# A hybrid decoder layer on eight cores: warm-up, widths, c_nat and row 0, and w_uq loaded ahead of the convolution's second parts

## The chip, the cores and the metric

The kernel runs on the 8 cores of one Trainium2 chip. Each core computes 64 of the 512 output positions, with no exchange between cores. The metric is the device time in microseconds of the slowest core. Engines are called by the names of the profile: PE is TensorE's matmul and PEld its weight load, DVE is VectorE, ACT is ScalarE, POOL is GpSimd, SP is SyncE, which issues the loads.

## The reference

One decoder layer: latent attention and a gated short convolution beside each other, then PEER, a mixer that looks up 16 of 16384 experts for each position and head. Cut to what matters:

```python
hn = rms_norm(h, norm1_g)
c_q, c_kv, k_rope, b_gate, c_gate, u = split(hn @ w_in)
attn = mla_attention(c_q, c_kv, k_rope, ...)     # q = rms_norm(c_q) @ w_uq; scores, softmax, values
conv = b_gate * causal_depthwise_conv3(c_gate * u)
h = h + concat(rms_norm(attn), rms_norm(conv)) @ w_out
# PEER, on x2 = rms_norm(h):
q = x2 @ w_query                                 # 8 heads, two sides of 128
v1, i1 = top_k(q[side 0] @ keys1.T, 16); v2, i2 = top_k(q[side 1] @ keys2.T, 16)
best, flat = top_k(v1[:, None] + v2[None, :], 16)
expert = i1[flat // 16] * 128 + i2[flat % 16]
h = h + sum_k softmax(best)_k * gelu(u[expert_k] . x2) * v[expert_k]
y = rms_norm(h, final_g)
```

## The kernel before

Everything is float32 (a few operands float32r). Each engine runs a list written by hand; semaphores join them. A core first computes the key-value projections of all 528 positions (they are cheap) and the rest for its own 64 positions plus a halo of 2.

**Loads.** SP issues the weights in one written order: the eight slices of x and `w_first` in turn, constants, then the convolution weights `w_conv[n]` in four parts each (`load_conv(n, h)`; part h holds k = 2h and 2h+1), with `w_uq`, `w_uk` and `limit` behind the first two parts of n = 0 and 1, then the rest, `w_uv`, `w_out[1]`. `w_out[0]`, `keys` and `wq[0]` wait for `kv_done` and `q_done`; `wq[1..3]` wait until the convolution's matmuls are done (`gates_done`).

**TensorE.** `WARM_UP` matmuls on a tile of zeros come first. Then the first projections: for each of eight k, a matmul for c_q (64 output rows, 256 columns), one for the last key tile (64 rows, 160 columns), and four for the key tiles (128 rows, 160 columns), with x as the loaded weights. A matmul in float32 shows as two passes (rows) in the trace. Behind it, the short attention steps (transposes, `w_uq`, `w_uk`, scores) wait for ScalarE or VectorE again and again; between them stand fillers: `conv_cu(ks)`, which multiplies x by `w_conv[0]` and `w_conv[1]` for some k, and `conv_b(ks)` for `w_conv[2]`. The two matmuls of a k in `conv_cu` write different halves of the output rows. Then, for four pairs of heads, the latent values: five matmuls with `c_nat` as the loaded weights over 128 columns of `pT` (`lat_done`), which ScalarE copies to `o_lat` (`lat_ready`), then `out_conv`, `out_attention`, and `search(p)` for the pairs of PEER heads: query, transposes and key scores.

**PEER.** The 128 partitions hold 64 positions of two heads, and there are 64 rows: 4 pairs of heads by 16 experts. `choose(p)` on VectorE takes the top 8 of each side, of their 64 sums the top 8, and from these the expert numbers (`look_up`, which increments `chosen`); then the second 8. For each row n, POOL issues an indirect DMA that gathers 128 expert rows of 8 KB (1.05 MB) into one of 14 slots of `ring`. Row 0 of a part waits for `chosen`; from row 14 on, POOL waits for `v_added`, until TensorE has used the slot. VectorE takes the dots of a row, in groups of 8, ScalarE the gelu and the scaled diagonal `w_diag`, TensorE adds the rows. On VectorE, choose(1) stands ahead of the dots of the first group.

Of the kernel before, what the change touches and what calls it, by code (L numbers as in the profile page):

```python
# [19 lines left out]
T = 512  # L20
# [25 lines left out]
WARM_UP = 2  # L46
# [45 lines left out]
def build_program(nc):  # L92
# [19 lines left out]
    with ctx:  # L112
# [106 lines left out]
        def bank(i, half):  # L219
            return Q[i][:, 512 * half:512 * half + 512]  # L220
# [15 lines left out]
        def sem(name):  # L236
            return ctx.enter_context(nc.semaphore(name))
# [42 lines left out]
        chosen, gate_exp = sem("chosen"), sem("gate_exp")  # L280
# [10 lines left out]
        def _(sp):  # L291
# [42 lines left out]
        def _(pe):  # L334
# [15 lines left out]
            for k in range(KD):  # L350
                pe.wait_ge(x_ready, k + 1)
                pe.wait_ge(wfirst_loaded[k], 16)
                last = mm(bank(1, 0)[0:TOK, 0:QL], x[:, k, HALO:OWN], w_first[:, k, 0:QL], k == 0, k == KD - 1)
                if k == KD - 1:
                    last.then_inc(cq_done, 1)
                mm(bank(2, 1)[MT:128, 0:KVL + ROPE], x[:, k, T:XPAD], w_first[:, k, QL:], k == 0, k == KD - 1)
                for t in range(KTILES - 1):
                    to = bank(0, t // 3)[:, (t % 3) * (KVL + ROPE):(t % 3 + 1) * (KVL + ROPE)]
                    last = mm(to, x[:, k, 128 * t:128 * (t + 1)], w_first[:, k, QL:], k == 0 and t % 3 == 0, k == KD - 1 and t >= 2)
# [43 lines left out]
            conv_cu(range(0, 3))  # L403
# [11 lines left out]
            conv_cu(range(3, 4))  # L415
# [16 lines left out]
            conv_cu(range(4, 5))  # L432
# [5 lines left out]
            conv_cu(range(5, 6))  # L438
# [8 lines left out]
            conv_cu(range(6, 7))  # L447
# [33 lines left out]
            conv_cu(range(7, KD))  # L481
# [12 lines left out]
            for i in range(PAIRS):  # L494
                pe.wait_ge(pT_ready, i + 1)
                if i == 0:
                    pe.wait_ge(z_ready, 1)
                if i == 1:
                    pe.wait_ge(max_ready, 3)
                if i >= 2:  # L500
                    pe.wait_ge(lat_ready, i - 1)
                cols = slice(128 * i, 128 * (i + 1))
                for t in range(4):
                    mm(lat_bank(i)[:, 0:128], c_nat[:, t, :], pT[:, t, cols], t == 0, False)
                mm(lat_bank(i)[:, 0:128], c_nat[meta, 4, :], pT_meta[meta, cols], False, True).then_inc(lat_done, 1)
                if i == 0:
                    turn_gates(1)
# [22 lines left out]
            pe.wait_ge(lat_ready, PAIRS)  # L530
# [116 lines left out]
        def _(sc):  # L647
# [161 lines left out]
        def _(dve):  # L809
# [209 lines left out]
            def choose(p):  # L1019
# [8 lines left out]
                chain(last)  # L1028
                chain(V.tensor_copy(topi_f[:, 1, first], topi[:, 1, first]))
# [3 lines left out]
                look_up(p, first, PART, digit[:, 0:2].rearrange("p s k -> p k s"))  # L1033
# [143 lines left out]
```

## Time and profile before

| | us |
|---|---|
| median of 3 runs | 306.44 |
| lowest, highest | 303.35, 306.86 |
| profiled execution | 303.24 |
| its span on the slowest core (core 6) | 301.4 |
| spans of the others | 297.5 to 301.3 |

Over the span PE is busy for 56%, DVE 51%, ACT 22% and POOL 20%; 92.42 MB are moved at 307 GB/s on average, 67.11 MB of them by the gathers. The span starts with a core's first instruction; the device time holds 1.8 us more. A mean busy share says little here, since the first 80 us and the gathers have different limits: the slices and the chain of waits are to be read first.

### The profile page before, as it was taken

How to read it: one execution, taken by the hardware profiler on the slowest of the kernel's cores; microseconds unless marked ns; L12 is line 12 of the kernel's file. 1: busy time of each engine (PE TensorE's matmuls, PEld its weight loads, DVE VectorE, ACT ScalarE, POOL GpSimd, SP SyncE). 2: the span in 40 equal slices, each digit the busy share in tenths (PEclk: the TensorE clock that was granted, in tenths of full speed). 3: DMA queues.
4: the chain of work that ended last, by engine and by line, in shares of the span. 5: the costliest groups of instructions: out<-in, count | busy, mean ns of one | idle time of the engine just before them, and what ended most of it. 6: DMA issues, size and time to landing. Idle time of an engine off the chain costs nothing.

```text
span 301.4 us, 2981 instructions; the slowest of 8 cores (297.5 to 301.4 us)
## 1 busy us (share of the span) xinstructions
PE 169.3 (56%) x1008; PEld 83.0 (28%) x1008; DVE 152.9 (51%) x455; ACT 66.6 (22%) x176; POOL 60.9 (20%) x68
## 2 busy tenths in 40 slices
PE   6997999999891002960980660290091066019553
PEld 2773455475660001340360210120030021002211
DVE  2545266534397934344993895534434334343351
ACT  2335226611212202010223330200020030020124
POOL 0000000000057400630550261063044026102000
PEclk9999999999998555895796595588578559558795
DMA  7999999999859999999999999999999999999940
GB/s 128 283 298 295 314 320 333 333 334 337 304 149 256 321 344 335 336 336 336 337 328 341 339 334 339 334 323 335 341 341 336 345 322 326 347 333 331 342 165 35
DMA packets 15651, 92.42 MB, mean 307 GB/s; under 512 B 2066, under 2 KB 3474, under 8 KB 6676
## 3 DMA queue, kind: packets, MB, share of 16 engines
q0 software_dynamic: 9216, 67.11, 66.5%
q1 hardware_dynamic: 6420, 25.12, 26.5%
q8 instruction: 8, 0.13, 0.2%
q14 instruction: 7, 0.06, 0.0%
HBM read 91.96 MB, written 0.26 MB: 306 GB/s over the span
## 4 chain that ended last, share of the span: by engine, by line
DMA 56%; PE 25%; DVE 5%; SPq 5%; issue 3%; POOL 3%; ACT 2%; DVEq 0%; POOLq 0%
DMA ring<-experts,expert 51%; PE Q L339 22%; DMA w_conv<-w_conv 5%; DVE ring L1071 3%; POOL ring L805 3%; SPq L295 2%; SPq L294 2%; ACT w_diag L649 1%; ACT acts L649 1%; PE Q L476 1%; DVE weight L1079 1%; SPq L302 1%; PE Q L400 0%; SPq L297 0%; PE Q L554 0%
## 5 line engine op out<-in xcount | busy, mean ns | idle before, releaser
L339 PE MATMUL Q<-ring,w_diag 128*64 128x512 f32 x256 | 73.1, 730 | 119.2 <-ACT w_diag L649 119.2
L1071 DVE CUSTOM_DVE_ANT_0 ring<-ring,Q 128x1024 f32<-128x1024 f32 x64 | 77.3, 1220 | 89.0 <-DMA ring<-experts,expert 88.8
L805 POOL DMA_INDIRECT ring<-experts,expert x64 | 60.7, 948 | 213.4 <-PE Q L339 117.6
L339 PEld LDWEIGHTS Q<-ring,w_diag 128*64 128x64 f32 x256 | 23.4, 168 | 166.0 <-issue 166.0
L649 ACT ACTIVATE acts<-dots,ss 128x8 f32<-128x8 f32 (+3 forms) x11 | 3.3, 299 | 121.4 <-DVEq L1074 121.4
L649 ACT ACTIVATE w_diag<-small_t,weight 128x64 f32<-128x64 f32 x64 | 18.0, 339 | 18.7 <-PE Q L339 15.2
L339 PE MATMUL Q<-w_conv,x 128*32 128x512 f32 (+1 forms) x96 | 18.9, 603 | 1.7 <-DMA w_conv<-w_conv 1.6
L339 PE MATMUL Q<-w_first_t,x 128*128 128x160 f32 (+2 forms) x96 | 16.6, 353 | 1.5 <-DMA w_first_t<-w_first 1.5
L339 PE MATMUL Q<-wq,hT 128*64 128x128 f32 x256 | 17.0, 277 | 0.0
L339 PEld LDWEIGHTS Q<-wq,hT 128*64 128x64 f32 x256 | 13.9, 137 | 3.5 <-issue 2.5
L339 PEld LDWEIGHTS Q<-w_first_t,x 128*128 128x128 f32 (+1 forms) x96 | 11.6, 186 | 7.8 <-issue 6.7
L649 ACT ACT_TABLE_LOAD x10 | 12.8, 1283 | 0.9 <-PEq L1172 0.7
L835 DVE TENSOR_SCALAR x<-x,small_t 128x528 f32<-128x528 f32 x8 | 4.0, 495 | 11.0 <-ACT sq L649 11.0
L649 ACT ACTIVATE sq<-x 128x528 f32<-128x528 f32 x8 | 5.1, 642 | 13.3 <-DMA x<-x_cols 13.3
L649 ACT ACTIVATE q_sb<-Q,ss 128x128 f32<-128x128 f32 x8 | 2.9, 367 | 20.7 <-PE Q L339 20.7
L339 PEld LDWEIGHTS Q<-w_conv,x 128*32 128x32 f32 (+1 forms) x96 | 4.8, 118 | 9.4 <-DMA w_conv<-w_conv 4.8
L1071 DVE DVE_READ_ACCUMULATOR2_ANT dots<- 128x1 f32 x64 | 5.3, 82 | 0.0
L1003 DVE MAX8 topv<-Q 128x8 f32<-128x128 f32 x8 | 2.3, 291 | 4.9 <-PE Q L339 4.9
L339 PE MATMUL Q<-keys_t,qT 128*128 128x128 f32 x16 | 3.9, 326 | 1.5 <-ACT qT L649 1.5
L649 ACT ACTIVATE probs<-shifted,row_neg 128x528 f32<-128x528 f32 x4 | 2.9, 735 | 7.7 <-DVE row_neg L913 7.7
L1079 DVE SCALAR_TENSOR_TENSOR weight<-acts,gate_inv,gate 128x8 f32<-128x8 f32 (+3 forms) x11 | 2.5, 224 | 4.3 <-ACT acts L649 4.3
L339 PE MATMUL Q<-junk 128*128 128x512 f32 x4 | 3.8, 1101 | 1.5 <-DVE junk L823 1.5
(183 smaller groups left out, 173.9 us busy)
## 6 DMA issues: line engine op xcount, KB each, us to landing
wq<-w_query SPq DMA_DIRECT2D x4, 2048.0 KB, 25.7
w_conv<-w_conv SPq DMA_DIRECT2D x12, 512.0 KB, 17.2
x<-x_cols SPq DMA_DIRECT2D x8, 264.0 KB, 7.9
w_out_conv<-w_out SPq DMA_DIRECT2D x1, 2048.0 KB, 24.6
w_out_att<-w_out SPq DMA_DIRECT2D x1, 2048.0 KB, 26.5
w_first_t<-w_first SPq DMA_DIRECT2D x8, 208.0 KB, 7.7
ring<-experts,expert POOLq DMA_INDIRECT x64, 22.6
w_uq_t<-w_uq SPq DMA_DIRECT2D x1, 768.0 KB, 15.1
```

The costliest lines, as they stand in the source:

```text
L294: sp.dma_start(x[:, k, 0:L], x_d[:, k, :]).then_inc(x_loaded[k], 16)
L295: sp.dma_start(w_first[:, k, :], wfirst_d[:, k, :]).then_inc(wfirst_loaded[k], 16)
L302: sp.dma_start(w_conv[n][:, ks, :], wconv_d[n][:, ks, :]).then_inc(wconv_loaded[n][h], 16)
L339: return nc.tensor.matmul(out, lhsT, rhs, start=start, stop=stop)
L476: nc.tensor.transpose(bank(2, 0)[:, 128 * t:128 * (t + 1)], probs[:, i % 2, 128 * t:128 * (t + 1)], ident)
L649: return nc.scalar.activation(to, src, f, **kw)
L805: nc.gpsimd.indirect_dma_start(ring[:, n % SLOTS, :], None, experts_d, bass.IndirectOffsetOnAxis(ap=expert[:, p, j:j + 1], axis=0)).then_i ...
L835: V.tensor_scalar(x[:, k, 0:L], x[:, k, 0:L], vec(V_G1, k), None, ALU.mult).then_inc(x_ready, 1)
L1003: chain(V.max(vals, values))
L1071: V.tensor_tensor_reduce(out=ring[:, i % SLOTS, 0:D], in0=ring[:, i % SLOTS, 0:D], in1=Q[0][:, :], scale=1.0, scalar=0.0, op0=ALU.mult, op ...
L1079: V.scalar_tensor_tensor(weight[:, p, part], acts[:, p, part], gate_inv[:, p:p + 1], gate[:, p, part], ALU.mult, ALU.mult).then_inc(weight ...
```

## The change

It has six parts, none of which changes what is computed.

1. `WARM_UP` goes from 2 to 4 matmuls.
2. In the loop over k of the first projections, the two 64-row matmuls come first for odd k and last for even k; before, they came first always. So matmuls of one form stand together across two steps.
3. SP loads `w_uq` ahead of the second parts of `w_conv[0]` and `w_conv[1]`.
4. TensorE's fillers follow: `conv_cu` runs k = 0, 1 ahead of the attention's transposes, where it ran 0, 1, 2; the filler ahead of `w_uq`'s matmuls goes, each later one takes an earlier k, and the last, behind scores(1), runs k = 5, 6, 7 where it ran 7.
5. The latent values are computed for two pairs at once, 256 columns wide: two groups of five matmuls and two copies, before four of each.
6. The best expert of choose(0) is the best of both sides, so one small operation gives row 0's number as soon as both top indices are there. It increments `top_chosen`, for which POOL waits for row 0; row 1 waits for `chosen`. `look_up` then leaves this number out.

```diff
-WARM_UP = 2
+WARM_UP = 4
...
-            for h in range(2):
-                load_conv(0, h)
-                load_conv(1, h)
+            load_conv(0, 0)
+            load_conv(1, 0)
             sp.dma_start(w_uq[:, :, :], wuq_d).then_inc(wuq_loaded, 16)
+            load_conv(0, 1)
+            load_conv(1, 1)
...
+                for narrow in (k % 2 == 1, k % 2 == 0):
+                    if narrow:
...
+                        continue
+                    for t in range(KTILES - 1):
...
-            conv_cu(range(0, 3))
+            conv_cu(range(0, 2))
...
-            conv_cu(range(3, 4))
...
-            conv_cu(range(4, 5))
+            conv_cu(range(2, 3))
...
-            conv_cu(range(5, 6))
+            conv_cu(range(3, 4))
...
-            conv_cu(range(6, 7))
+            conv_cu(range(4, 5))
...
-            conv_cu(range(7, KD))
+            conv_cu(range(5, KD))
...
-            for i in range(PAIRS):
-                pe.wait_ge(pT_ready, i + 1)
+            for i in range(PAIRS // 2):
+                pe.wait_ge(pT_ready, 2 * i + 2)
...
-                cols = slice(128 * i, 128 * (i + 1))
+                cols = slice(256 * i, 256 * (i + 1))
...
-                if j % PART == 0:
+                if n == 0:
+                    pool.wait_ge(top_chosen, 1)
+                elif n == 1 or j % PART == 0:
                     pool.wait_ge(chosen, n // PART + 1)
...
+                if p == 0:
+                    with nc.allow_low_precision(reason="whole numbers below NK * NK"):
+                        V.scalar_tensor_tensor(expert[:, p, 0:1], topi[:, 0, 0:1], float(NK), topi[:, 1, 0:1], ALU.mult, ALU.add).then_inc(top_chosen, 1)
```

TensorE's list around the first attention steps, with what each instruction waits for (`wconv_loaded0_1` is part 1 of `w_conv[0]`). Before:

```order
L339 MATMUL Q<-w_conv,x 64x512 [waits wconv_loaded0_1]
L339 MATMUL Q<-w_conv,x 64x512 [waits wconv_loaded1_1]
L407 MATMUL Q<-small_t,cqn 128x64 [waits cqn_ready]
L407 MATMUL Q<-small_t,cqn 128x64
L413 MATMUL Q<-small_t,c_nat 128x128 [waits c_ready]
L413 MATMUL Q<-small_t,c_nat 128x128 x3
```

The same place now, down to the matmuls of part 1:

```order
L417 MATMUL Q<-small_t,c_nat 128x128 [waits c_ready]
L417 MATMUL Q<-small_t,c_nat 128x128 x3
L340 MATMUL Q<-w_uq_t,cqT 64x512 [waits keys_taken,cqT_ready,wuq_loaded]
L340 MATMUL Q<-w_uq_t,cqT 64x256
L340 MATMUL Q<-w_uq_t,cqT 64x512
L340 MATMUL Q<-w_uq_t,cqT 64x256
L432 MATMUL Q<-small_t,k_parts 128x128 [waits k_rotated]
L432 MATMUL Q<-small_t,k_parts 128x128 x3
L433 MATMUL Q<-small_t,c_nat 128x16
L434 MATMUL Q<-small_t,k_parts 128x16
L340 MATMUL Q<-w_conv,x 64x512 [waits wconv_loaded0_1]
L340 MATMUL Q<-w_conv,x 64x512 [waits wconv_loaded1_1]
```

The first matmuls of part 1 moved from ahead of the transposes of `cqn` and `c_nat` to behind `w_uq`'s matmuls and the transposes of `k_parts`.

SP's list at the convolution's first parts, as a difference:

```order
-L302 DMA w_conv<-w_conv 128x1024 x4
-L307 DMA w_uq_t<-w_uq 128x1536
-L308 DMA w_uk_t<-w_uk 128x512
-L309 DMA limit_t<-limit 128x10
+L302 DMA w_conv<-w_conv 128x1024 x2
+L306 DMA w_uq_t<-w_uq 128x1536
+L302 DMA w_conv<-w_conv 128x1024 x2
+L309 DMA w_uk_t<-w_uk 128x512
+L310 DMA limit_t<-limit 128x10
```

Only `w_uq` has moved, past two loads.

VectorE's list at the start of choose(0), now:

```order
L1006 MAX topv<-Q 128x8 [waits keys_scored]
L1007 MAX_INDEX topi<-topv,Q 128x8 [waits dve_step]
L1020 TENSOR_TENSOR cand<-topv 128x64
L1030 TENSOR_SCALAR topi_f<-topi 128x8
L1034 SCALAR_TENSOR_TENSOR expert<-topi 128x1 [waits dve_step]
L1035 CAST topi_f<-topi 128x8
L1006 MAX best<-cand 128x8 [waits dve_step]
```

The instruction at L1034 is new; the others stand as before, and `look_up`'s three operations follow.

## Rows read from the trace of the kernel before

**Rows 1.** Spans: us from first to last instruction, mean granted clock.

```profile
core 3: 301.3 us, clock 0.779
core 6: 301.4 us, clock 0.788
```

**Rows 2.** The page's 40 slices of 7.5 us, core 6: GB/s moved.

```profile
GB/s 128 283 298 295 314 320 333 333 334 337 304 149 256 321 344 335 336 336 336 337 328 341 339 334 339 334 323 335 341 341 336 345 322 326 347 333 331 342 165 35
```

**Rows 3.** Chain that ended last, core 6: start us, us, what.

```profile
93.55 22.61 DMA ring<-experts,expert
...
273.59 18.37 DMA ring<-experts,expert
```

**Rows 4.** Windows of core 6: busy us by engine, then PEclk, DMA share, GB/s.

```profile
82.00:87.20 5.20, 5.20 (x66) 3.46 (x64) 4.75 (x30) 0.60 (x1) 2.01 (x2) 1.00 0.22 87
87.20:90.00 2.80, 2.80 (x41) 2.13 (x35) 2.53 (x15) 0.65 (x2) 2.05 (x3) 1.00 1.00 284
```

**Rows 5.** Windows of core 3, same columns.

```profile
82.80:88.00 5.20, 5.20 (x66) 3.46 (x63) 4.68 (x29) 0.60 (x1) 2.51 (x3) 1.00 0.09 38
120.00:150.00 30.00, 17.13 (x102) 8.57 (x102) 18.50 (x37) 4.54 (x17) 7.48 (x8) 0.67 0.96 317
```

**Rows 6.** Timeline of PE, core 6, first stage: start us, us, operation, idle before.

```profile
1.49 3.78 PE L339 MATMUL Q<-junk 128*128 128x512 f32 x4 [1.49 <-DVE junk L823]
6.43 3.52 PE L339 MATMUL Q<-w_first_t,x 128*64 128x256 f32 x12 [1.15 <-DMA w_first_t<-w_first]
10.27 13.06 PE L339 MATMUL Q<-w_first_t,x 128*64 128x256 f32 x84 [0.32 <-DMA w_first_t<-w_first]
```

**Rows 7.** Weight loads in step k=2, core 6.

```profile
12.67 1.11 PEld L339 LDWEIGHTS Q<-w_first_t,x 128*128 128x128 f32 x8 [0.38 <-issue]
```

**Rows 8.** Timeline of core 6, 29 to 41 us, PE, ACT and PEld.

```profile
29.15 1.07 PE L339 MATMUL Q<-w_conv,x 128*64 128x512 f32 x2 [1.37 <-DMA w_conv<-w_conv]
30.46 1.07 PE L339 MATMUL Q<-w_conv,x 128*64 128x512 f32 x2 [0.23 <-DMA w_conv<-w_conv]
31.89 0.52 ACT L649 ACTIVATE cqT<-Q,small_t 128x64 f32<-128x64 f32 x2 [3.97 <-PE Q L407]
32.31 1.08 PE L339 MATMUL Q<-w_conv,x 128*64 128x512 f32 x4
33.22 1.88 PE L339 MATMUL Q<-w_uq_t,cqT 128*64 128x512 f32 x8
...
40.08 0.19 PEld L339 LDWEIGHTS Q<-w_conv,x 128*64 128x64 f32 x2 [0.40 <-DMA w_conv<-w_conv]
```

**Rows 9.** Issues of w_uq and wq[0], KB and us to landing, and wq's first use.

```profile
17.17 0.44 SPq L307 DMA_DIRECT2D w_uq_t<-w_uq  x1
w_uq_t<-w_uq SPq DMA_DIRECT2D x1, 768.0 KB, 15.1
38.71 0.35 SPq L324 DMA_DIRECT2D wq<-w_query  x1
wq<-w_query SPq DMA_DIRECT2D x1, 2048.0 KB, 31.1
74.06 0.88 PEld L339 LDWEIGHTS Q<-wq,hT 128*64 128x64 f32 x16 [0.45 <-issue]
```

**Rows 10.** Timeline of PE, core 6: the first latent group.

```profile
59.33 1.16 PE L339 MATMUL Q<-pT,c_nat 128*128 128x128 f32 x8
60.42 0.48 PE L339 MATMUL Q<-pT_meta,c_nat 16*128 16x128 f32 x2
```

**Rows 11.** Timeline of core 6: choose(0)'s second index, and POOL's row 0.

```profile
82.03 0.29 DVE L1004 FIND_INDEX8 topi<-topv,Q 128x8 uint32<-128x128 f32 x1
84.72 1.07 POOL L805 DMA_INDIRECT ring<-experts,expert  x1 [84.28 <-DVE expert L1012]
```

**Rows 12.** Timeline of core 3: ScalarE in search(1), and POOL's row 14.

```profile
95.21 0.37 ACT L649 ACTIVATE q_sb<-Q,ss 128x128 f32<-128x128 f32 x1 [8.81 <-remote]
131.75 0.93 POOL L805 DMA_INDIRECT ring<-experts,expert  x1 [29.97 <-PE Q L339]
```

More of the change, by code:

```diff
@@ L279, in build_program @@
             sem("query_done"), sem("query_ready"), sem("query_turned"), sem("queryT_ready"), sem("keys_scored"), sem("scores_read"))
-        chosen, gate_exp = sem("chosen"), sem("gate_exp")
+        top_chosen, chosen, gate_exp = sem("top_chosen"), sem("chosen"), sem("gate_exp")
         u_dotted, part_dotted, gelu_ready, weight_ready, diag_ready, v_added = (
@@ L352, in _ @@
                 pe.wait_ge(wfirst_loaded[k], 16)
[L353 to L359, printed above, removed]
+                for narrow in (k % 2 == 1, k % 2 == 0):
+                    if narrow:
+                        last = mm(bank(1, 0)[0:TOK, 0:QL], x[:, k, HALO:OWN], w_first[:, k, 0:QL], k == 0, k == KD - 1)
+                        if k == KD - 1:
+                            last.then_inc(cq_done, 1)
+                        mm(bank(2, 1)[MT:128, 0:KVL + ROPE], x[:, k, T:XPAD], w_first[:, k, QL:], k == 0, k == KD - 1)
+                        continue
+                    for t in range(KTILES - 1):
+                        to = bank(0, t // 3)[:, (t % 3) * (KVL + ROPE):(t % 3 + 1) * (KVL + ROPE)]
+                        last = mm(to, x[:, k, 128 * t:128 * (t + 1)], w_first[:, k, QL:], k == 0 and t % 3 == 0, k == KD - 1 and t >= 2)
             last.then_inc(kv_done, 1)
@@ L491, in _ @@
             turn_probs(3)
[L494 to L495 removed]
+            for i in range(PAIRS // 2):
+                pe.wait_ge(pT_ready, 2 * i + 2)
                 if i == 0:
                     pe.wait_ge(z_ready, 1)
[L498 removed]
+                else:
                     pe.wait_ge(max_ready, 3)
[L500 to L502 removed]
+                cols = slice(256 * i, 256 * (i + 1))
                 for t in range(4):
[L504 to L505 removed]
+                    mm(lat_bank(i)[:, 0:256], c_nat[:, t, :], pT[:, t, cols], t == 0, False)
+                mm(lat_bank(i)[:, 0:256], c_nat[meta, 4, :], pT_meta[meta, cols], False, True).then_inc(lat_done, 1)
                 if i == 0:
@@ L529, in _ @@
             pe.wait_ge(wuv_loaded, 16)
-            pe.wait_ge(lat_ready, PAIRS)
+            pe.wait_ge(lat_ready, PAIRS // 2)
             for h in range(HEADS):
@@ L724, in _ @@
             copy_turned(3)
-            for i in range(PAIRS):
+            for i in range(PAIRS // 2):
                 sc.wait_ge(lat_done, i + 1)
-                act(o_lat[:, 128 * i:128 * (i + 1)], lat_bank(i)[:, 0:128], ACT.Copy, scale=small[:, V_GKV:V_GKV + 1]).then_inc(lat_ready, 1)
+                act(o_lat[:, 256 * i:256 * (i + 1)], lat_bank(i)[:, 0:256], ACT.Copy, scale=small[:, V_GKV:V_GKV + 1]).then_inc(lat_ready, 1)
             for n in range(2):
@@ L1004, in next8, with look_up @@
                 return V.max_index(idx, vals, values)
-            def look_up(p, part, n, rank):
+            def look_up(p, part, n, rank, known=0):
                 ranks = iota[:, 0:n].unsqueeze(1).unsqueeze(1).broadcast_to([128, PART, 2, n])
@@ L1011, in look_up @@
                 with nc.allow_low_precision(reason="whole numbers below NK * NK, of which all but two terms are zero"):
-                    V.tensor_reduce(expert[:, p, part], hit[:, :, :, 0:n], AX.XY, ALU.add).then_inc(chosen, 1)
+                    V.tensor_reduce(expert[:, p, part.start + known:part.stop], hit[:, known:, :, 0:n], AX.XY, ALU.add).then_inc(chosen, 1)
             def pair_up(to, a, b):
@@ L1032, in choose @@
                 chain(V.tensor_scalar(digit[:, 1], flat[:, :], 7, None, ALU.bitwise_and))
-                look_up(p, first, PART, digit[:, 0:2].rearrange("p s k -> p k s"))
+                look_up(p, first, PART, digit[:, 0:2].rearrange("p s k -> p k s"), 1 if p == 0 else 0)
                 V.tensor_scalar(neg_best[:, p:p + 1], best[:, p, 0:1], -1.0, None, ALU.mult)
```

## Prediction

> **What bounds the kernel now.** The cores' spans come first [rows 1]: cores 3 and 6 end last, within 0.1 us. The profiled execution took 303.24 us, 1.8 us more than its longest span; the median of the three timed runs is 306.44 us, the quickest 303.35. I forecast a difference on the profiled execution and take it off the median.
>
> The slices of the page then show what kind of kernel it is [rows 2]: the transfers move 330 to 340 GB/s from 45 us to the end, save two slices near 83 us (149 and 256 GB/s). Behind this dip are the 64 gathers, 67.11 MB of the 92.42 MB moved; the chain of waits spends its second half on them [rows 3]: it stands on a landing row for 18 to 22 us at a time, and the last row lands at 273.59 + 18.37 = 291.96 us, 9.4 us before the span's end. So the end is: when the gathers start, plus 64 rows at a fixed rate, plus a tail that the change leaves alone. Work ahead of the gathers counts only through that start, and an earlier start counts only as far as the transfer engines were idle. The windows tell how far [rows 4, 5]: core 6 moves 87 GB/s between 82.0 and 87.2 us and 284 right behind; core 3 moves 38 GB/s between 82.8 and 88.0.
>
> What sets the start? choose(0) on VectorE, and before it a TensorE that is busy almost without a break once the convolution's second parts have landed at 30.46 [rows 8].
>
> **The change part by part.** *Warm-up.* The four junk passes run from 1.49 to 5.27 us, 0.9 us a pass, and k=0 then takes 3.52 us for twelve rows, while the seven later steps take 13.06/7 = 1.87 us each [rows 6]. Both are half the rate of later passes (0.45 us per 512 columns at 32.31 [rows 8]). Four more passes end at 7.0 (at 0.43 us) to 8.3 us (at 0.85). k=0 starts that much later than 6.43, but if it then takes 1.87 us it ends at 8.9 to 10.2, and k=1 cannot start before its data at 10.27. Worth on core 6: 0; at worst, with a slow k=0 behind, 8.3 + 3.5 - 10.3 = 1.5 us lost.
>
> *Alternating order in the k loop.* Weight loads of the 128-column form are preceded by 0.38 us of idle time where they follow the 64-column form [rows 7]. Before, that change comes eight times, now four: 1.5 us, were TensorE the limit. But the next work is `conv_cu`, which waits for transfers: TensorE idles 1.37 us at 29.15 [rows 8] whenever it arrives. The cover is that wait; I count 0.2 us, bounds 0 and 1.5. The Trainium skill, TensorEngine Tiling (Array Packing), section Key Properties, says that changing the tiling mode, not just the tile, drains TensorE. By that rule the changes back to the 64-column form would cost as much again, and the saving would be 3 us where the row gives 1.5; the row shows the gap for one direction, and either sum would vanish in the wait that follows.
>
> *w_uq ahead, fillers later.* Before: two matmuls of k=2 wait, idle 1.37 and 0.23 us, and because their operands land apart they run one after the other, 1.07 us each, where a pair together takes 0.9 us at 32.31 (33.22 - 32.31). Lost: 1.6 + 0.9 = 2.5 us. Their queue holds the cq transposes, though ScalarE has waited 3.97 us for these [rows 8]. Now k=0 and 1 end at about 27.8, transposes (0.9 us) at 28.7, and w_uq's matmuls wait for w_uq. It landed at 17.17 + 15.1 = 32.3 [rows 9], behind 1 MB of convolution parts (about 3 us at 336 GB/s [rows 2]) which it now precedes: 29.5 us, bounds 28.7 and 32.3. Wait: 0.8. q_done then comes at 31.4 and k_turned's transposes end at 32.1; the second parts, with w_uq in front, land at about the old 32.3: wait 0.2. Idle 1.0 in place of 2.5: gain 1.5 us. A further wait of 0.40 us at 40.08 [rows 8] goes, since the matmuls for the last parts now stand behind scores(1): 0.4. The fillers themselves are moved, not saved. SP's q_done wait opens some 4 us earlier, so w_out_att and wq[0] are issued sooner, but the queue ahead of them holds the same bytes: wq[0] still lands at 38.71 + 31.1 = 69.8 us, against a need at 74.06 [rows 9]. That caps TensorE's advance at 4.2 us.
>
> *c_nat at width 256.* A group is eight passes in 60.42 - 59.33 = 1.09 us, 0.136 each, and two short ones in some 0.4, together 1.5 us, four times: 6.0 us [rows 10]. At double width a pass lies between 0.23 (half of the 0.45 us per 512 columns at 32.31) and 0.27 us (twice 0.136), and a group between 2.4 and 2.9. I take 2.4, as the wide passes show no gaps: 4.8 us for two, a gain of 1.2, bounds 0.2 and 1.4. Behind stand out_conv's matmuls, which wait for VectorE's mix_ready; if that comes late, at most these 1.2 us are lost again.
>
> Sum for TensorE: 0.2 + 1.5 + 0.4 + 1.2 = 3.3 us (bounds -0.9, from (a) below with the low ends, and 4.2).
>
> *Row 0.* Index 0 of the second side is there at 82.32; POOL issues row 0 at 84.72 [rows 11]. With one 1-element operation between, and the same 0.27 us to POOL, it issues at about 82.9: 1.8 us. Row 1 still waits for `chosen`, 0.1 us later than before, but a row occupies the engines for some 3.1 us (1.05 MB at 336 GB/s [rows 2]), so row 1 comes in time. Row 0 starts 3.3 + 1.8 = 5.1 us earlier.
>
> **From an earlier start to the end.** On core 6 data flow from 82.1 instead of 87.2; what was moved there, at 87 GB/s, is still to be moved: 5.1 x (1 - 87/336) = 3.8 us. On core 3, 5.1 x (1 - 38/336) = 4.5 us, but another limit stands there. ScalarE waits 8.81 us in search(1), on something that the profile calls remote, and row 14 is issued only at 131.75 [rows 12]; the first 14 rows last until about 88.0 + 14 x 3.1 = 131.4, and the window from 120 to 150 moves 317 GB/s instead of 336 [rows 5]. That chain runs through search(1), choose(1) and eight dots, and moves by TensorE's 3.3 us, not by row 0's 1.8. So core 3 gains 3.3 and ends at 298.0, core 6 at 297.6. **Forecast: 3.3 us less, 299.9 us for the profiled execution, 303.1 us for the median.** Its own range is 301.6 to 304.6.
>
> **The rivals.** (a) *w_uq does not land early.* If it lands at 32.3 as before, the idle time is 32.3 - 28.7 = 3.6 us in place of 2.5. TensorE's sum is 0.2 - 1.1 + 0.4 + 1.2 = 0.7; core 3 gains only this: 305.7. For it: issues share 16 engines, and the landings in rows 9 took longer than their own bytes. Against: a smaller queue in front.
>
> (b) *The slow first gathers are part of the dip.* The window from 87.2 to 90 moves 284 GB/s and the slice there 256 [rows 2, 4]. If row 0 alone in front and the weights' tail beside it fill this ramp too, and core 3's chain keeps up, up to 2 us come on top of core 3's 4.5: 299.9.
>
> (c) *Slower: one more remote wait on cores 0 to 3.* Place: search(1), ScalarE's copies between `final_gain` and choose(1). The wait of 8.81 us [rows 12] stands behind POOL's first issues. Row 0 is issued 1.8 us earlier against TensorE, so the `final_gain` copy ahead of it falls into the burst as well. If it gets a wait of its own of 8.8 us, row 14 of core 3, which already bounds it, moves by -3.3 + 8.8 = 5.5 us, and the end with it: 311.9. It decides once the added wait is longer than 3.3 us. Against: core 6 has the same order and no such wait, so the cause need not be the order at all.
>
> (d) *The start moves and nothing is gained*, because wq[2] and wq[3], which fill the transfers until the dip, merely compete with the first rows: 306.4. Against: the 5.2 us window at 87 GB/s [rows 4].
>
> **How the numbers follow.** Forecast 0.56, (a) 0.15, (b) 0.13, (c) 0.06, (d) 0.10. The range leaves out (c) and the edges of (b) and (d), and allows for the timed runs lying 3.5 us apart: 299.4 to 305.9. A change of 2%, 6.1 us, is about what a measurement of this kernel can tell from none; below 300.3 lie (b) in most of its part and a little of the forecast: faster 0.13, within 2% 0.82, slower 0.05.
>
> **What the changed profile would show.** Right: w_uq's first matmul at 29 to 30 us; no wait for w_conv at k=2 over 0.5 us; lat groups of about 2.4 us; POOL's first issue at 79.6 on core 6, row 1 some 1.9 us behind; the dip at 83 us gone or down to one slice above 240 GB/s; row 14 of core 3 at 128. Wrong: w_uq's matmul near 32, wq[0] waited for, a ScalarE wait called remote before `final_gain`, or a dip that has only moved. The forecast fails most easily if the idle time at 83 us is not what an earlier start fills, or if the cores that share the memory slow one another once all of them gather sooner.

## The result, and the profile after

The changed kernel takes 301.16 us (median of 4 runs, 300.94 to 301.39); the kernel before, run beside it, 305.19 us (median of 4, 303.35 to 306.86). The ratio is 0.990, 95% interval 0.987 to 0.993: faster by 3.0 us (2.1 to 3.9), which is within 2%. The medians lie 4.0 us apart, but the ratio compares only executions in the faster of the two states that this kernel runs in, so it is the number to go by.

The forecast was 3.3 us less, which from its base of 306.44 us made 303.1. The measured 301.16 lies below the 301.6 to 304.6 that the prediction allowed the forecast alone, and inside its whole range of 299.4 to 305.9. The profiled execution fell by 2.3 us, from 303.24 to 300.94; the prediction had 299.9 for it.

The spans of cores 3 and 6 were 301.3 and 301.4 us [rows 1]. Each is over 3 us shorter. Core 1 is now the last, at 299.1 us; it had 300.8.

```profile
core 1: 299.1 us, clock 0.754
core 3: 298.2 us, clock 0.772
core 6: 297.8 us, clock 0.797
```

The 40 slices of core 1, 7.5 us each: granted TensorE clock in tenths, then GB/s moved. Of the dip at 83 us in [rows 2], slices of 256 and 289 are left. A second dip stands at 127 to 142 us, 256 and 285.

```profile
PEclk9997999999995555568688576577567559558995
GB/s 127 297 262 292 314 354 342 324 353 329 305 256 289 345 334 335 335 256 285 335 336 342 330 335 333 337 337 333 351 320 342 329 329 345 339 338 332 343 204 35
```

The second dip is deeper, but not new: core 6 of [rows 2] lies on the other die, which has none. Core 1, the kernel before and then the changed one:

```profile
127.00:142.00 15.00, 12.48 (x76) 5.68 (x76) 9.41 (x17) 2.54 (x9) 7.15 (x8) 0.74 0.96 294
127.00:142.00 15.00, 13.84 (x85) 6.66 (x83) 7.67 (x14) 1.29 (x4) 7.50 (x8) 0.71 0.89 273
```

The windows of [rows 4] (core 6) and [rows 5] (core 3), now: 87 GB/s has become 258, 38 has become 306. The window from 120 to 150 us on core 3 moved 317 and now 283.

```profile
82.00:87.20 5.20, 5.20 (x63) 3.45 (x59) 4.69 (x31) 1.24 (x3) 3.46 (x5) 1.00 0.74 258
```

```profile
82.80:88.00 5.20, 3.07 (x49) 2.60 (x48) 4.71 (x26) 0.60 (x1) 4.12 (x5) 1.00 0.94 306
120.00:150.00 30.00, 20.70 (x112) 9.91 (x114) 17.97 (x49) 5.90 (x21) 8.54 (x9) 0.67 0.90 283
```

The first stage of PE on core 6, against [rows 6]: the four more junk passes take 6.12 - 3.78 = 2.3 us and end at 7.61, between the 7.0 and 8.3 of the prediction. k = 0 now takes 1.83 us instead of 3.52, and the seven later steps 1.90 + 10.40 us, with a stop of 0.24 between them, instead of 13.06 us.

```profile
1.49 6.12 PE L340 MATMUL Q<-junk 128*128 128x512 f32 x8 [1.49 <-DVE junk L826]
7.45 1.83 PE L340 MATMUL Q<-w_first_t,x 128*128 128x160 f32 x12
9.99 1.90 PE L340 MATMUL Q<-w_first_t,x 128*64 128x256 f32 x12 [0.72 <-DMA w_first_t<-w_first]
12.13 10.40 PE L340 MATMUL Q<-w_first_t,x 128*128 128x160 f32 x72 [0.24 <-DVE x L838]
```

What [rows 8] showed at 29 to 34 us stands now at 25.6 to 30.4 on core 6: one wait for `w_conv`, of 0.67 us, and none for `w_uq`, which was issued at 15.57 and landed after 12.7 us, at 28.3. The last line is a later filler (k = 4), which waits 1.05 us for its weights.

```profile
25.59 1.93 PE L340 MATMUL Q<-w_conv,x 128*64 128x512 f32 x6 [0.67 <-DMA w_conv<-w_conv]
27.45 0.33 PE L411 MATMUL Q<-small_t,cqn 64*128 64x64 f32 x2
27.72 0.66 PE L417 MATMUL Q<-small_t,c_nat 128*128 128x128 f32 x4
28.50 1.90 PE L340 MATMUL Q<-w_uq_t,cqT 128*64 128x512 f32 x8
...
37.37 1.07 PE L340 MATMUL Q<-w_conv,x 128*64 128x512 f32 x2 [1.05 <-DMA w_conv<-w_conv]
```

The same place on core 1. The wait is 1.25 us, and the same six passes behind it take 3.43 us instead of 1.93.

```profile
26.26 3.43 PE L340 MATMUL Q<-w_conv,x 128*64 128x512 f32 x6 [1.25 <-DMA w_conv<-w_conv]
29.63 0.33 PE L411 MATMUL Q<-small_t,cqn 64*128 64x64 f32 x2
```

Core 1 in the window 26.2 to 28 us: the granted clock is 0.50, the lower level (1.2 GHz), where core 6 has 1.00. Ahead of it TensorE had stood idle for 1.25 us.

```profile
26.20:28.00 1.80, 1.74 (x4) 0.52 (x5) 1.68 (x8) 0.84 (x2) 0.00 (x0) 0.50 0.97 256
```

Such a fall is neither peculiar to the change nor set by the length of the pause. On core 6 of the kernel before, the clock stayed at 1.00 behind a pause of 1.37 us [rows 8]. With row 0 changed alone (row0_only below, with the old warm-up and the old loop) core 3 waited 0.51 us for `w_conv` until 25.88 us, and then had 0.50. Core 6 before, then core 3 of row0_only:

```profile
28.00:30.00 2.00, 0.85 (x2) 0.19 (x2) 1.56 (x5) 0.00 (x0) 0.00 (x0) 1.00 1.03 282
26.00:28.50 2.50, 2.50 (x6) 0.57 (x6) 2.34 (x11) 1.56 (x3) 0.00 (x0) 0.50 0.99 337
```

The latent values on core 6, in place of [rows 10]: a group is 60.88 - 58.33 = 2.55 us, and the second 63.91 - 61.38 = 2.53.

```profile
58.33 1.99 PE L340 MATMUL Q<-pT,c_nat 128*128 128x256 f32 x8
60.26 0.69 PE L340 MATMUL Q<-pT_meta,c_nat 16*128 16x256 f32 x2
60.88 0.66 PE L404 MATMUL Q<-small_t,gates 128*128 128x128 f32 x4
61.38 1.89 PE L340 MATMUL Q<-pT,c_nat 128*128 128x256 f32 x8
63.20 0.69 PE L340 MATMUL Q<-pT_meta,c_nat 16*128 16x256 f32 x2
63.91 0.65 PE L340 MATMUL Q<-w_out_conv,mixed_g 128*64 128x512 f32 x2
```

Row 0 on core 6, against [rows 11]: the one-element operation stands 0.40 us behind the second index, and GpSimd issues at 81.05, row 1 1.89 us later.

```profile
80.21 0.29 DVE L1007 FIND_INDEX8 topi<-topv,Q 128x8 uint32<-128x128 f32 x1
80.61 0.15 DVE L1034 SCALAR_TENSOR_TENSOR expert<-topi 128x1 uint32<-128x1 uint32 x1
```

```profile
81.05 1.07 POOL L808 DMA_INDIRECT ring<-experts,expert  x1 [80.60 <-DVE expert L1034]
82.94 0.94 POOL L808 DMA_INDIRECT ring<-experts,expert  x1 [0.82 <-DVE expert L1015]
```

Core 3, against [rows 12]: ScalarE's first wait in search(1) is longer (13.29 us, before 8.81), and row 14 is issued at 127.87, before 131.75. `final_gain` has no such wait.

```profile
83.14 0.60 ACT L650 ACTIVATE final_gain_rows<-Q 128x512 f32<-128x512 f32 x1 [4.54 <-PE Q L340]
97.03 0.37 ACT L650 ACTIVATE q_sb<-Q,ss 128x128 f32<-128x128 f32 x1 [13.29 <-remote]
101.53 0.28 ACT L650 ACTIVATE qT<-Q 128x128 f32<-128x128 f32 x1 [4.13 <-remote]
```

```profile
80.43 1.07 POOL L808 DMA_INDIRECT ring<-experts,expert  x1 [79.98 <-DVE expert L1034]
...
96.97 0.94 POOL L808 DMA_INDIRECT ring<-experts,expert  x1 [0.27 <-issue]
127.87 0.94 POOL L808 DMA_INDIRECT ring<-experts,expert  x1 [29.96 <-PE Q L340]
```

What ScalarE waits for at 97.03 us are query matmuls of TensorE. TensorE's passes on cores 3 and 6, and ScalarE's copy of them on core 6:

```profile
83.03 2.84 PE L340 MATMUL Q<-wq,hT 128*64 128x128 f32 x48
83.65 2.84 PE L340 MATMUL Q<-wq,hT 128*64 128x128 f32 x48
85.66 0.37 ACT L650 ACTIVATE q_sb<-Q,ss 128x128 f32<-128x128 f32 x1 [1.31 <-PE Q L340]
```

On core 6 the copy starts within 2.01 us of the first of these passes. On core 3 they have all ended at 85.87 us (the ends are modelled), and the copy starts 11.2 us later. So the work was done, and ScalarE was not told of it.

**Two measures that every experiment below uses.** One is GpSimd's first issue, as a mean of the eight cores: 84.29 us before, 80.01 after. Five kernels with the same front part lie between 79.6 and 80.3, so differences below some 0.5 us tell little. The other is the idle transfer time of a window, its length times (1 - GB/s / 336): core 3's window of 30 us at 283 GB/s holds 30 x (1 - 283/336) = 4.7 us. As means of four cores, in us:

| kernel | first issue | idle 80 to 100, cores 0-3 / 4-7 | idle 120 to 150, cores 0-3 / 4-7 |
|---|---|---|---|
| before | 84.29 | 5.7 / 5.9 | 1.2 / 0.0 |
| after | 80.01 | 2.0 / 1.8 | 2.7 / 0.1 |
| row0_only | 82.17 | 3.8 / 3.5 | 2.6 / 0.1 |
| wuq_only | 82.63 | 3.6 / 4.8 | 2.3 / 0.0 |
| lat_only | 83.49 | 5.0 / 4.9 | 1.7 / 0.1 |
| warm_order_only | 84.00 | 5.4 / 5.5 | 1.6 / 0.0 |
| before_hold6 | 83.97 | 5.6 / 5.3 | 0.0 / 0.0 |
| after_hold6 | 79.87 | 1.7 / 2.0 | 0.2 / 0.0 |
| after_hold4 | 80.30 | 2.7 / 1.7 | 0.3 / 0.0 |
| after_pad12 | 79.78 | 1.4 / 1.7 | 3.4 / 0.3 |
| after_vector_copies | 79.63 | 1.3 / 1.3 | 0.1 / 2.9 |
| hold4_no_warm_order | 80.15 | 2.0 / 2.4 | 0.1 / 0.1 |
| hold4_no_row0 | 81.97 | 3.8 / 3.2 | 0.0 / 0.1 |

So the change fills 3.7 us of the dip on cores 0 to 3 and 4.1 on cores 4 to 7. On cores 0 to 3 it loses 1.5 us again ahead of row 14, on the others nothing to speak of (0.1). That leaves 2.1 and 3.9 us; the spans fell by 1.6 and 3.2 us in the mean. So some 0.5 to 0.7 us of this count does not reach the end, and why is not shown.

### The profile page after: what moved, and what is told of

Its sections match the earlier page's. It is cut to its first block, busy times and chain, and to the rows that moved or that the text cites. A ratio compares the mean times of both kernels' runs of the same rounds, so it can differ in the third digit from the quotient of the medians.

```text
span 299.1 us, 2946 instructions; the slowest of 8 cores (293.1 to 299.1 us)
## 1 busy us (share of the span) xinstructions
PE 176.9 (59%) x992; PEld 86.4 (29%) x992; DVE 151.9 (51%) x456; ACT 66.2 (22%) x174; POOL 60.7 (20%) x68
## 4 chain that ended last, share of the span: by engine, by line
DMA 35%; PE 33%; another core or an unknown queue 10%; DVE 9%; ACT 4%; SPq 4%; issue 3%; POOL 0%; DVEq 0%; POOLq 0%
DMA ring<-experts,expert 31%; PE Q L340 30%; DVE ring L1077 5%; DMA w_conv<-w_conv 4%; SPq L294 2%; SPq L295 1%; ACT w_diag L650 1%; ACT L650 1%; PE Q L586 1%; ACT acts L650 1%; PE Q L479 1%; ACT q_sb L650 1%; DVE weight L1085 1%; PE Q L404 0%
## 5 line engine op out<-in xcount | busy, mean ns | idle before, releaser
L340 PE MATMUL Q<-ring,w_diag 128*64 128x512 f32 x256 | 77.8, 771 | 92.8 <-ACT w_diag L650 92.8
L340 PEld LDWEIGHTS Q<-ring,w_diag 128*64 128x64 f32 x256 | 24.4, 175 | 143.2 <-issue 143.2
L340 PE MATMUL Q<-wq,hT 128*64 128x128 f32 x256 | 20.3, 303 | 2.5 <-issue 2.4
L340 PEld LDWEIGHTS Q<-wq,hT 128*64 128x64 f32 x256 | 16.3, 151 | 7.0 <-issue 6.1
L340 PE MATMUL Q<-w_first_t,x 128*128 128x160 f32 (+2 forms) x96 | 14.1, 324 | 1.4 <-DMA w_first_t<-w_first 1.4
L586 PE MATMUL Q<-small_t,q_sb 128*128 128x128 f32 x8 | 2.9, 364 | 10.9 <-issue 8.7
L340 PE MATMUL Q<-keys_t,qT 128*128 128x128 f32 x16 | 4.8, 388 | 7.3 <-ACT qT L650 7.3
L340 PE MATMUL Q<-junk 128*128 128x512 f32 x8 | 5.6, 870 | 1.5 <-DVE junk L826 1.5
L340 PEld LDWEIGHTS Q<-keys_t,qT 128*128 128x128 f32 x16 | 3.0, 232 | 9.1 <-ACT qT L650 8.7
## 6 DMA issues: line engine op xcount, KB each, us to landing
ring<-experts,expert POOLq DMA_INDIRECT x64, 24.3
```

The costliest lines, as they stand in the source:

```text
L586: nc.tensor.transpose(bank(3, 0)[:, 128 * side:128 * (side + 1)], q_sb[:, side, :], ident).then_inc(query_turned, 1)
```

## Experiments: one part of the change alone

The theory is the prediction's sum; each part is tried on the kernel before, and all four kernels ran beside the same runs of it (median 304.03 us).

**Row 0 alone.** Its edit:

```diff
-                if j % PART == 0:
+                if n == 0:
+                    pool.wait_ge(top_chosen, 1)
+                elif n == 1 or j % PART == 0:
```

with the small operation of choose(0) and the shortened `look_up`.

> The kernel before with the edit for row 0 alone (its own small operation and semaphore; row 1 waits for `chosen`). By the prediction's steps: GpSimd's first issue 1.8 us earlier (84.72 to 82.9 on core 6), nothing else ahead of it moves, row 14 of cores 0 to 3 stays at 128 to 132 us; core 6 gains 1.8 x (1 - 87/336) = 1.3 us, cores 0 to 3 nothing, so the time of the slowest core falls by 0 to 1.3 us (ratio 0.996 to 1.000). Rival (b), row 0 alone fills the slow ramp of the first gathers: all cores gain the full 1.8 us or more, ratio 0.994 or less. Rival (d): ratio 1.000 and the same dip, only earlier.

Measured: 303.45 us, ratio 0.998 (0.994 to 1.002). The first issue is 2.1 us earlier. The dip shrinks by 1.9 us on cores 0 to 3 and 2.3 us on cores 4 to 7, all of the advance and not 1 - 87/336 of it, so rival (b) is right about what happens at the start. In time the sum's 0.996 to 1.000 holds, and (b)'s 0.994 stands at the interval's edge. On cores 0 to 3 the idle time ahead of row 14 grows by 1.4 us, since row 14 stays at 128 to 131 us. The last row is issued 1.9 to 3.0 us earlier on cores 4 to 7, but 0.2 to 0.7 us later on cores 0 to 3.

**w_uq and the fillers alone.**

```diff
-            for h in range(2):
-                load_conv(0, h)
-                load_conv(1, h)
+            load_conv(0, 0)
+            load_conv(1, 0)
             sp.dma_start(w_uq[:, :, :], wuq_d).then_inc(wuq_loaded, 16)
+            load_conv(0, 1)
+            load_conv(1, 1)
```

with the six edits of `conv_cu`.

> The kernel before with the load order of w_uq and the places of the fillers alone. By the prediction's steps: first w_uq matmul at 29.5 instead of 31.6 to 33.7 us, GpSimd's first issue 1.9 us earlier (1.5 + 0.4), row 14 of cores 0 to 3 earlier by as much, time 1.4 to 1.9 us less (ratio 0.994 to 0.995). Rival (a), w_uq lands late: the first issue 1.1 us later, ratio above 1.000. A third reading, from the changed kernel's trace, where w_uq was never waited for by more than 0.3 us: the whole 2.5 us of idle time and slow passes goes and the first issue is 2.9 us earlier, unless the convolution's first parts have become the wait.

Measured: 303.36 us, ratio 0.995 (0.991 to 0.999). The mean of w_uq's first matmul moves from 32.38 to 29.37 us, the first issue by 1.66. The stages between show where the rest went: the transposes of `q_parts` start 3.4 us earlier (40.64 to 37.24), but those of `probs`, behind scores(1) and the larger last filler, only 1.66 us (47.06 to 45.40). The fillers are moved, as the prediction said; two more k of them, 1.7 us, stand behind scores(1) now. On cores 0 to 3 row 14 is issued 1.3 us earlier, and the idle time ahead of it still grows by 1.1 us.

**Latent values alone.**

```diff
-                cols = slice(128 * i, 128 * (i + 1))
+                cols = slice(256 * i, 256 * (i + 1))
```

and the loops and waits that follow from it.

> The kernel before with the 256-column latent values alone. By the prediction's steps: two groups of 2.4 us for four of 1.5, GpSimd's first issue 1.2 us earlier, time 0.9 to 1.2 us less (ratio 0.996 to 0.997). Rival: VectorE's mix_ready is late, nothing moves behind the groups, ratio 1.000. The low bound of the prediction (2.9 us a group) gives 0.2 us.

Measured: 302.92 us, ratio 0.998 (0.994 to 1.002), so the time tells neither the sum nor its rival. First issue 0.80 us earlier. From the first latent matmul to `out_conv`'s first it takes 5.58 us in the mean of eight cores, before 6.41.

**Warm-up and order alone.** `WARM_UP = 4` and the alternating k loop.

> The kernel before with four warm-up matmuls and the alternating order in the k loop alone. By the prediction's steps: the k loop ends earlier, by up to 1.5 us, and TensorE then waits for w_conv instead; GpSimd's first issue 0.2 us earlier, ratio 0.999 to 1.000. Rival: TensorE's loop is the limit there after all, 1.5 us earlier at the first issue. Rival on the other side: the longer warm-up pushes k = 0 past the landing of k = 1 and the first issue comes up to 1.5 us later.

Measured: 304.54 us (lowest 303.19), beside 304.03 (lowest 302.80): no difference that can be told. The loop of the first projections ends at 22.66 instead of 23.96, 1.3 us earlier. The transposes of `cqn` stand only 0.3 us earlier (30.32, before 30.61), those of `q_nope` nowhere (36.61, before 36.63), and the first issue is 0.29 us earlier.

The four advances of the first issue add up to 4.87 us, all together they give 4.28.

## Experiments: the second dip

In every kernel above, cores 0 to 3 show ScalarE's waits called remote in search(1), most of them two (one on core 1 of `wuq_only`, a third and one of VectorE's on cores 0 and 2 of some). The last of them ends 0.7 to 4.2 us behind the last of GpSimd's fourteen issues. Theory: the issues themselves hold these waits up, so that row 14's chain is as long as the burst. Rivals: the transfers' traffic; a place in ScalarE's list (its instructions are loaded in between); ScalarE alone; and, for the time, that cores 4 to 7 set it anyway.

**A burst of six rows instead of fourteen**, on the changed kernel:

```diff
+                if n == 6:
+                    pool.wait_ge(queryT_ready, 4)
                 if n >= SLOTS:
                     pool.wait_ge(v_added, n - SLOTS + 1)
```

> The changed kernel with one more wait: GpSimd issues rows 0 to 5, then waits until ScalarE has made search(1)'s last copy (queryT_ready 4) before row 6. My theory: ScalarE's waits called remote on cores 0 to 3 (16 to 18 us in sum) last as long as GpSimd's burst of fourteen issues; with six issues they end by 88 to 90 us, qT follows by 93 instead of 99 to 102, row 14 of cores 0 to 3 is issued at 116 to 119 us as on cores 4 to 7 (125 to 128 before), the window from 120 to 150 us moves 330 GB/s or more on every core, and the slowest core gains 1 to 3 us against the changed kernel (301.16): 298 to 300. Rival, the waits have nothing to do with the burst: they last as long as before, row 6 is then issued at 100 us, when the six rows have run out, and the time is 1 to 3 us longer than the changed kernel's. Rival, the starving at 125 us costs nothing, since cores 4 to 7 set the end: row 14 earlier, time unchanged at 301.

Measured: 299.66 us beside 304.31, ratio 0.986 (0.983 to 0.990). On each of cores 0 to 3 one wait is left, 6 us long; it ends at 88.93 on core 3, 1.5 us behind the sixth issue's end. ScalarE, core 3:

```profile
88.93 0.37 ACT L650 ACTIVATE q_sb<-Q,ss 128x128 f32<-128x128 f32 x1 [6.05 <-remote]
89.83 0.28 ACT L650 ACTIVATE qT<-Q 128x128 f32<-128x128 f32 x1 [0.54 <-PE Q L586]
```

GpSimd, core 3: rows 5, 6, 13 and 14. Row 14 is issued 10.8 us earlier than in the changed kernel.

```profile
86.31 1.10 POOL L810 DMA_INDIRECT ring<-experts,expert  x1 [0.27 <-issue]
94.15 0.93 POOL L810 DMA_INDIRECT ring<-experts,expert  x1 [6.74 <-ACT qT L650]
...
102.59 0.94 POOL L810 DMA_INDIRECT ring<-experts,expert  x1 [0.27 <-issue]
117.03 0.93 POOL L810 DMA_INDIRECT ring<-experts,expert  x1 [13.51 <-PE Q L340]
```

The second dip is gone. Six rows at 3.1 us each occupy the transfers until about 98 us, and they ran on (302 GB/s on core 1, 80 to 90 us) while its wait ended at 88.59. So the wait's length follows the issues, and not the data that are still queued. The spans of cores 0 to 3 fall to 294.4, 295.7, 297.0 and 295.6 us; those of cores 4 to 7 are 296.2 in the mean, as in the changed kernel.

**The same on the kernel before.**

> The kernel before with the same wait of GpSimd before row 6. If the step of the prediction that cores 0 to 3 are limited by row 14 holds in this kernel too: row 14 at 119 to 122 us instead of 128 to 132, and core 3 falls by 1 to 2 us, while core 6 stays; time 0 to 1.5 us less (ratio 0.995 to 1.000). If the waits are not the burst's: row 6 issued past 104 us, time longer than before.

Measured: 302.70 us, ratio 0.994 (0.991 to 0.998): the kernel before was held back by the burst too. Row 14 of cores 0 to 3 at 119.0 to 120.9 us, before 128.1 to 131.8.

**A burst of four rows.** The same edit with n == 4.

> As after_hold6, with the wait before row 4. If the length of the burst sets the remote waits, they are some 2.4 us shorter still than with six rows and qT is there by 91. Rows 0 to 3 hold the transfers until about 80 + 4 x 3.1 = 93 us, so nothing starves if search(1) ends by then; if it ends later, a new dip shows at 93 us and the time is up to 2 us above that of after_hold6.

Measured: 299.47 us, ratio 0.985 (0.981 to 0.989). Two of the eight cores still show a wait, of 3 us. Core 3:

```profile
86.99 0.37 ACT L650 ACTIVATE q_sb<-Q,ss 128x128 f32<-128x128 f32 x1 [3.10 <-remote]
87.82 0.28 ACT L650 ACTIVATE qT<-Q 128x128 f32<-128x128 f32 x1 [0.46 <-PE Q L586]
```

No new dip shows behind the four rows: from 90 to 100 us the idle time is 0.6 to 0.7 us, as in the changed kernel.

On core 3 the last such wait ends 6.4 us after the first of four issues (80.59), 9.4 us after the first of six (79.58), and 21.1 after the first of fourteen (80.43): about 1.5 us more for each row more, where the issues themselves stand 1.21 us apart. On the page a GpSimd issue is 0.94 us long. The Trainium skill, Perfetto Trace Analysis, section "DMA Instruction — SWDGE (GPSIMD)", says that the profiler's end of such an instruction is the moment when its descriptors are written, not when the data have moved. The trace agrees: the median row of the changed kernel lands 24.3 us after its issue. The last wait ends 1.1, 1.5 and 3.6 us behind the last bar of the burst on core 3, so the bars alone do not tell when the burst's effect is over.

**ScalarE's list shifted by twelve instructions.**

```diff
+            for n in range(12):
+                act(table[:, 1 + n:2 + n], eps[:, :], ACT.Square)
             for k in range(KD):
                 sc.wait_ge(x_loaded[k], 16)
```

> The changed kernel with twelve idle one-column activations ahead of ScalarE's first square, so that each later instruction stands twelve places further on in its list. If the remote waits are made by something tied to a place in ScalarE's list, such as the loading of its instructions, they move to another instruction (or out of search(1)) on all of cores 0 to 3. If they are tied to GpSimd's burst, they stay at q_sb and qT of search(1), 16 to 18 us in sum, and row 14 stays at 125 to 128 us. The time is that of the changed kernel, or up to 0.5 us more.

Measured: 300.74 us, ratio 0.988 (0.984 to 0.993), as the changed kernel. The waits stay on q_sb and qT of cores 0 to 3 (16.6 to 17.5 us in sum), row 14 at 126.1 to 128.3. So it is not a place in the list. Nor is it a load of instructions: on core 3 of the changed kernel those in this stretch land at 81.6 and 90.8 us, and the waits end at 97.03 and 101.53.

**VectorE makes the copies of search(1)**, between choose(0) and choose(1):

```diff
+                dve.wait_ge(query_done, n + 1)
...
+                V.tensor_scalar(q_sb[:, side, :], bank(2, side)[:, 0:128], ss2[:, 2:3], None, ALU.mult).then_inc(query_ready, 1)
...
+                V.tensor_copy(qT[:, side, :], bank(3, 0)[:, 128 * side:128 * (side + 1)]).then_inc(queryT_ready, 1)
             choose(1)
```

> The changed kernel with the four copies of search(1) (q_sb and qT, two sides) made by VectorE between choose(0) and choose(1), instead of by ScalarE; GpSimd's burst of fourteen stays. If only ScalarE is held up by the burst: no wait of VectorE called remote, qT of the second side by 92 us on all cores, row 14 of cores 0 to 3 at 117 to 120 us, time as with the shorter bursts (299.5). If the burst holds up whoever waits there for TensorE: VectorE shows the waits, 1.5 us for each row issued, so that they end 20 to 21 us after GpSimd's first issue, row 14 at 125 to 128, and the time stays at 301.

Measured: 300.73 us beside 303.96, ratio 0.989 (0.985 to 0.992). These executions ran on another chip, and there the waits stand on cores 4 to 7 and none on 0 to 3. They are now VectorE's. VectorE, core 4:

```profile
95.99 0.35 DVE L1092 TENSOR_SCALAR q_sb<-Q,ss 128x128 f32<-128x128 f32 x1 [7.25 <-remote]
101.75 0.29 DVE L1095 COPY qT<-Q 128x128 f32<-128x128 f32 x1 [5.41 <-remote]
```

Core 3 of the same execution has no such wait:

```profile
87.17 0.34 DVE L1092 TENSOR_SCALAR q_sb<-Q,ss 128x128 f32<-128x128 f32 x1
87.98 0.29 DVE L1095 COPY qT<-Q 128x128 f32<-128x128 f32 x1 [0.47 <-PE Q L586]
```

Row 14 is issued at 125.4 to 128.1 us on cores 4 to 7 and at 114.4 to 119.5 on cores 0 to 3. Core 4, 120 to 150 us:

```profile
120.00:150.00 30.00, 20.66 (x118) 9.65 (x120) 20.11 (x63) 6.26 (x22) 9.49 (x10) 0.74 0.92 293
```

So either engine is held up while it waits for TensorE's signal, on the cores of one die; which die differs between the two chips, though all cores run the same lists. The table's last column changes sides with it, and core 4 is the last, at 300.9 us.

**With the burst of four, without two parts of the change.** `WARM_UP = 2` and the old k loop:

> after_hold4 without two of the change's parts: two warm-up matmuls again, and the old order in the k loop. By the prediction's step, these parts are worth 0.2 us, since the wait for w_conv hides the rest: the k loop ends 1.2 us later (24.0 instead of 22.8 us), the waits for w_conv at 24 to 26 us go, no core shows half the clock between 25.5 and 29 us, and GpSimd's first issue is 0.3 us later; time within 0.5 us of after_hold4. Rival: the shorter loop is worth its full 1.2 us once w_uq is ahead: first issue 1.2 us later, time 0.9 to 1.2 us more.

Measured: 299.60 us, ratio 0.986 (0.983 to 0.989). The k loop ends at 24.28 instead of 23.13 us and q_sb's first transpose stands at 75.31 instead of 75.37: the two parts bring nothing measurable. (This run and the next were on the second chip, after_hold4 on the first.) On core 3 of this kernel TensorE still waits 0.62 us for `w_conv`, and its granted clock stays 1.00.

**With the burst of four, with the old row 0:**

> after_hold4 with the old row 0 (it waits for `chosen`, as all rows of a part do). GpSimd's first issue 1.8 to 2.1 us later (82.2), row 4 not moved, since it waits for ScalarE in either kernel (at 91 us). My theory: with the short burst no part of an early row 0 is given back at row 14, so this costs the whole transfer time that row 0 fills, 1.4 to 1.9 us: ratio against the kernel before 0.005 to 0.006 above after_hold4's 0.9847. Rival: row 0 was paid for elsewhere (the rows behind it are not earlier), so the time is that of after_hold4.

Measured: 300.14 us, ratio 0.987 (0.985 to 0.990). First issue 1.7 us later, 1.4 us more idle transfer time at 80 to 100 us, and 0.7 us in the mean issue of the last row (269.85, against 269.19). Row 4 has not moved, as expected: 90.8 to 92.4 us on the four cores that wait, against 91.2 to 91.6. In time it is 0.0027 of 304, 0.8 us, or 0.5 us beside hold4_no_warm_order on the same chip, and the intervals overlap: the direction is as the theory has it, the size is half or less, and neither the 1.4 nor the rival's zero is excluded by the times.

The changed kernel with a short burst lies below the change itself: 299.5 to 299.7 us, 0.9847 and 0.9862 against 0.9902. Beside the changed kernel with padding, which ran on the same chip, that is 1.1 to 1.3 us, but the intervals overlap. On the kernel before, the gain of a short burst is 0.6% and its interval excludes 1.

## Why the prediction came out right, and where it did not

*What bounds the kernel.* Right in the main, though its reading of [rows 2] as 330 to 340 GB/s throughout is too smooth (304 just ahead of the dip, 322 to 347 behind it). The kernels of the table follow it: from 150 us on each core moves 332 to 337 GB/s in all of them (150 to 260 us), and what differs is the idle transfer time at 80 to 100 and at 120 to 150 us.

*Warm-up and order.* Right as far as can be told (0.2 forecast, 0.29 measured, both below what the measure resolves). The loop does end 1.3 us earlier, and the wait for `w_conv` takes it. The order alone was to save 1.5 us in the loop, by the 0.38 us gap of [rows 7]; the seven later steps of core 6 are 0.8 us shorter (12.30 instead of 13.06). The order and the warm-up were not tried apart, so how much of the 1.3 us is the order's and how much the quicker k = 0's is not shown. The warm-up's upper bound of 8.3 us counts all eight passes at 0.85 us; with the first four as measured it is 5.27 + 3.4 = 8.7, and nothing hung on it.

Two cores ran at the lower clock behind that wait, core 1 at 26.2 and core 3 at 26.0 us, and core 1's six passes took 1.5 us more. Whether a wait brings this is not settled by the runs. The Trainium skill, TensorE: Matmul & The Clock Gate, section "What's actually happening", says of this clock that "the default state is throttled, and activity releases the throttle". The rows of core 1 agree, 0.50 behind a pause and 1.00 again from 30 us; the pause of 1.37 us that left core 6 of the kernel before at 1.00 shows that a pause alone does not tell.

*w_uq and the fillers.* Right in mechanism: first matmul at 29.1 in the mean of eight cores (29.5 forecast), no wait for it over 0.3 us, no wait for `wq[0]`. Rival (a) is refuted. The size is 1.66 for 1.9 us. The term of 0.4 us, for the wait that was to go, did not come on core 6: instead of 0.40 us at 40.08, TensorE waits 1.05 us at 37.37 for the fillers that stand ahead of it now. Two sums of the working are a little off: the passes one after the other cost 2 x 1.07 - 0.91 = 1.2 us and not 0.9, and 32.3 less 3 us is 29.3.

*Latent values.* The step that was mis-sized: 1.2 forecast, 0.80 to 0.85 measured. A group is 2.55 us instead of 2.4: its eight passes take 1.93 us (0.24 each, where 0.23 gives 1.84), the two short ones 0.62. That is inside the bounds of 2.4 to 2.9 us. (The gain's upper bound of 1.4 us would need groups of 2.3.)

*TensorE's sum.* 3.3 forecast; 2.43 measured at the first transpose of q_sb in search(0) (77.60 to 75.17, means of eight). The sum's lower bound of -0.9 left out the 1.5 us that the warm-up could lose; it was not needed.

*Row 0.* 1.8 forecast, 1.85 behind TensorE's advance. The first issue is 4.3 us earlier and not 5.1, and on core 6 at 81.05, not 79.6.

*From the start to the end.* This step failed in its factor, and by luck that made up for the start: two errors of opposite sign. An advance was to count for 0.74 (core 6) of its length. It counts for 3.7 to 4.1 of 4.3 us at the dip, 0.85 to 0.95, since the slow first gathers are filled as well: the idle time from 90 to 100 us fell from 1.6 to 0.6 us. That is rival (b)'s mechanism, and by this estimate it would have made the kernel faster than forecast had the start come 5.1 us earlier. Core 6 gained 3.6 us (3.8 forecast), core 3 3.1 (3.3 forecast). This closeness tells less than it seems: the span of one core moves by more than 1 us between executions (core 5 of the changed kernel has 293.1 to 297.9), and core 1, which the prediction did not look at, gained 1.7 and is the last.

*Row 14 on core 3.* Right that this chain limits those cores and takes back what row 0 gives: row0_only shows it (1.4 of its 2.1 us lost again), and the short bursts do. Row 14 moved to 127.87, forecast 128. Wrong was the chain's description: it was to follow TensorE's 3.3 us, while it follows the waits in search(1), whose end goes with GpSimd's burst. On core 3 row 14 is issued 23.2 us behind ScalarE's last copy there in both kernels (108.55 to 131.75, now 104.68 to 127.87), and the last of the waits called remote ends 3.86 us earlier. That 128 was met is therefore in part luck. And TensorE's share is not safe from this chain either: wuq_only loses 1.1 us there.

*Rival (c).* The added wait before `final_gain` did not come, though on core 3 that copy (83.14) now stands 2.7 us behind the first issue. The burst does hold up waits in search(1), but by its length, not once for each instruction: cores 0 to 3 wait 16.0 to 17.4 us in sum on two instructions where they waited 15.2 to 18.9 before. The argument used against the rival, that core 6 has the same order and no such wait, did not carry: on another chip core 6 is among those that wait.

*Rival (d)* is refuted by the ratio.

What stays open: why half a microsecond of the filled idle time does not reach the end; when a pause costs TensorE its clock; why one die is affected and the other not; how a burst of issues can hold up a signal between two other engines (the profile shows only that it was remote); and how much an early row 0 is worth once the burst is short.

## What to carry to other kernels

Where the end is a stream of transfers at a fixed rate, count the idle transfer time in windows before and after: an earlier start that leaves a new dip at the first reused buffer has not been earned yet. Where one engine can issue a dozen gathers at once, look at what the others wait for while it does; here one more wait on GpSimd, which split the burst, brought some 1.2 us in the medians beside the 3.0 of the six edits, with overlapping intervals. Before time is cut from a stage, look at what it waits for next: 1.3 us saved ahead of a wait brought at most 0.3 us. And read the wait of every core, not of the slowest alone: the two dies showed different limits, and the limit changed sides with the chip.

## What the runs showed of the hardware beyond that

A burst of indirect DMAs on GpSimd, each a gather of 128 expert rows, delays what another engine of the same core sees of TensorE's signals. The last such wait ends 5.7 to 6.4 us behind the first of four issues, 7.1 to 9.4 us behind the first of six, and 17.9 to 21.1 us behind the first of fourteen; one wait lasts up to 13.3 us. It stands on the cores of one die. ScalarE and VectorE are both hit. On one chip these were cores 0 to 3, in all eight kernels profiled there, as in the two kernels of the case; on another, cores 4 to 7 in all three. With a burst of four, two of the four cores showed it on the first chip, and all four on the second, 2.9 to 4.5 us long.
